# Inverting the softmax sums on VectorE directly from PSUM, in four pieces per pass, in the attention stage of a hybrid attention and mixture-of-experts layer

### What is the reference?

```python
def one_block(args):                       # latent attention, 8 heads, 1280 keys, 1024 queries
    qn_b, qrr_b, qr0_b = args
    s_nope = jnp.einsum('bqhd,bkhd->bhqk', qn_b, kn_all)
    s_rope = jnp.concatenate([jnp.einsum('bqhr,bkr->bhqk', qr0_b, kr_ctx),
                              jnp.einsum('bqhr,bkr->bhqk', qrr_b, kr_lat)], axis=-1)
    p = jax.nn.softmax((s_nope + s_rope).astype(jnp.float32) * ATTN_SCALE, axis=-1)
    return jnp.einsum('bhqk,bkhd->bqhd', p.astype(v_all.dtype), v_all)
```

### Which lines change?

The two small TensorE slots of a pass (four transposes of the sums, four that spread the inverse) go, with the three small operations that served them: the copy of the sums, the copy of the inverse (both ScalarE) and the reciprocal of 128x4 (VectorE). In their place VectorE inverts partitions 64 to 127 of the output bank into SBUF, 64x128 at a time, at steps 2, 4, 6 and 8 of the next pass, and the product stands at step 9 and no longer at step 8. After the last pass the four pieces come one after the other, ahead of the last product.

```diff
-SUM_AT, INV_AT = 4, 7
+INVERT_AT = (2, 4, 6, 8)
+OUTPUT_AT = 9
...
-    for g in range(PASSES):
-        at = NT * (g + 1)
-        steps[at + (SUM_AT if g + 1 < PASSES else LAG)].append((("sum", g), "a"))
-        steps[at + (INV_AT if g + 1 < PASSES else LAG)].append((("inv", g), "a"))
...
-                elif kind == "sum":
-                    pe.wait_ge(sums_kept, name[1] + 1)
-                    for u in range(4):
-                        mm = nc.tensor.transpose(o[:, u * ROPE:(u + 1) * ROPE], sums[VD:VD + ROPE, u * P:(u + 1) * P],
-                                                 ident[VD:VD + ROPE, VD:VD + ROPE])
-                elif kind == "inv":
-                    slot_cleared(pe, ("sum", name[1]))
-                    for u in range(4):
-                        mm = nc.tensor.transpose(o[0:VD, u * P:(u + 1) * P], inv_sum[:, u:u + 1].to_broadcast([P, VD]), ident)
...
-                if kind == "inv":
-                    if name[1] >= 1:
-                        act.wait_ge(O_kept, name[1])
-                    ins = nc.scalar.copy(sums[0:VD, :], o[0:VD, :])
...
-            def keep_sums(g):
-
-                act.wait_ge(values_done, NT * (g + 1))
-                nc.scalar.copy(sums[VD:VD + ROPE, :], bank(BANK_O[g % 2])[VD:VD + ROPE, :]).then_inc(sums_kept, 1)
...
-                elif kind == "sum":
-                    ins = nc.vector.reciprocal(inv_sum[:, :], o[:, 0:4 * ROPE:ROPE])
...
+            def invert(g, u):
+
+                o, cols = bank(BANK_O[g % 2]), slice(u * P, (u + 1) * P)
+                dve.wait_ge(values_done, NT * (g + 1))
+                if g >= 1:
+                    dve.wait_ge(O_kept, g)
+                nc.vector.reciprocal(inverse[0:VD, cols], o[VD:P, cols]).then_inc(inverted, 1)
+
             def keep_output(g):
...
-                slot_cleared(dve, ("inv", g))
+                dve.wait_ge(inverted, 4 * (g + 1))
...
-                                        o[0:VD, :], sums[0:VD, :], ALU.mult).then_inc(O_kept, 1)
+                                        o[0:VD, :], inverse[0:VD, :], ALU.mult).then_inc(O_kept, 1)
...
-                if t == INV_AT + 1 and g >= 1:
+                if t in INVERT_AT and g >= 1 and s < STEPS:
+                    invert(g - 1, INVERT_AT.index(t))
+                if t == OUTPUT_AT and g >= 1:
                     keep_output(g - 1)
...
+            for u in range(4):
+                invert(PASSES - 1, u)
             keep_output(PASSES - 1)
```

More of the change, by code:

```diff
@@ L312, in build @@
         prob_hi = [rounded["prob_parts"][:, 512 * n:512 * (n + 1)] for n in (3, 4)] + [part(O_FREE, 512)]
-        sums = cut(O_FREE + 512, 512)
+        inverse = cut(O_FREE + 512, 512)
         wout = cut(OF, KD * D, KD)
@@ L376, in build @@
         top = sb("top", [P, 2, 8])
-        inv_sum = sb("inv_sum", [P, 4])
         warm = sb("warm", [P, 1])
@@ L418, in build @@
         cleared = {"a": sem("cleared_a"), "b": sem("cleared_b")}
-        sums_kept, O_kept = sem("sums_kept"), sem("O_kept")
+        inverted, O_kept = sem("inverted"), sem("O_kept")
         rope_ready, odd_rope = sem("rope_ready"), sem("odd_rope")
@@ L1429, in evac @@
                     return
-                if kind == "inv":
-                    if name[1] >= 1:
-                        act.wait_ge(O_kept, name[1])
-                    ins = nc.scalar.copy(sums[0:VD, :], o[0:VD, :])
-                elif kind == "shift":
+                if kind == "shift":
                     p, half = (name[1] // 2) % 2, name[1] % 2
@@ L1546, in _ @@
                     exp(s)
[L1547 to L1551, removed]
                 if s % (2 * NT) == VALUES_AT and s < STEPS - 2 * NT:
@@ L1554, in _ @@
                 for name, b in named:
-                    if name[0] in SPLIT or (b == "a" and name[0] not in ("shift", "sum")):
+                    if name[0] in SPLIT or (b == "a" and name[0] != "shift"):
                         evac(name, b)
@@ L1810, in _ @@
                 for name, b in named:
-                    if (b == "b" and name[0] not in SPLIT) or name[0] == "sum":
+                    if b == "b" and name[0] not in SPLIT:
                         evac(name, b)
```

### Where does the old version spend its time?

How to read it: one execution, slowest core, us unless ns; L and a number is a source line. 1 busy time by engine, 2 the same in 40 slices (tenths; PEclk the granted TensorE clock), 3 DMA queues, 4 the chain that set the end, 5 groups by cost and what they waited for, 6 DMA issues and landing times.

```text
span 1518.7 us, 22694 instructions
## 1 busy us (share of the span) xinstructions
PE 1388.8 (91%) x7589; PEld 1034.3 (68%) x7590; DVE 873.3 (58%) x1635; ACT 532.7 (35%) x1017; POOL 471.3 (31%) x586
## 2 busy tenths in 40 slices
PE   4999987999999989999999899999999999999950
PEld 1546554766777766444435788898988989989950
DVE  5279786677576783254348455445455454454446
ACT  0300235777777767121120233223233223232212
POOL 1000259323242322234400233333333333333327
PEclk9999997999999999999999999999999999999985
DMA  9844310000000011611243699959799798884453
GB/s 321 297 139 139 111 32 0 1 1 1 0 1 28 3 40 49 222 42 42 78 181 121 230 347 344 277 131 294 201 344 287 214 291 226 250 257 102 97 149 155
DMA packets 133221, 229.49 MB, mean 151 GB/s; under 512 B 6285, under 2 KB 100870, under 8 KB 133126
## 3 DMA queue, kind: packets, MB, share of 16 engines
q1 hardware_dynamic: 117302, 170.67, 32.3%
q0 software_dynamic: 15872, 58.20, 16.3%
HBM read 187.96 MB, written 42.47 MB: 152 GB/s over the span
## 4 chain that ended last, share of the span: by engine, by line
PE 55%; DMA 22%; DVE 10%; ACT 4%; issue 4%; POOL 3%; DVEq 1%; SPq 1%; POOLq 0%; ACTq 0%
DMA acc_rows<-arena,id_out 20%; PE psum L700 9%; PE psum L591 6%; PE psum L711 4%; PE psum L615 4%; PE psum L1189 4%; PE psum L1206 3%; PE psum L1382 2%; PE psum L1342 2%; PE psum L1366 2%; PE psum L1385 2%; PE psum L1367 2%; PE psum L1368 2%; PE psum L1383 2%; DVE arena L972 2%
## 5 line engine op out<-in xcount | busy, mean ns | idle before, releaser
L700 PEld LDWEIGHTS psum<-arena 128*128 128x128 f32 x2560 | 292.2, 193 | 12.6 <-issue 9.1
L700 PE MATMUL psum<-arena 128*128 128x128 f32 x2560 | 295.5, 277 | 4.7 <-issue 3.0
L972 DVE SCALAR_TENSOR_TENSOR arena<-psum,w_now,gates 128x512 f32<-128x512 f32 x108 | 76.1, 746 | 189.3 <-DMA acc_rows<-arena,id_out 169.7
L711 PE MATMUL psum<-parts 128*128 128x512 f32 x648 | 163.5, 401 | 15.3 <-DVE parts L965 15.3
L763 ACT ACTIVATE arena<-psum 128x128 f32<-128x128 f32 x108 | 30.0, 278 | 350.7 <-PE psum L700 350.7
L711 PEld LDWEIGHTS psum<-parts 128*128 128x128 f32 x648 | 118.7, 190 | 42.0 <-DVE parts L965 18.9
L1521 ACT ACTIVATE arena<-psum 128x512 f32<-128x512 f32 x160 | 95.6, 597 | 81.2 <-PE psum L1368 77.5
L1053 POOL DMA_INDIRECT acc_rows<-arena,id_out x54 | 107.4, 1988 | 27.2 <-issue 27.2
L591 PE MATMUL psum<-arena 128*128 128x512 f32 x256 | 112.8, 600 | 1.5 <-DVE arena L1787 1.5
L1946 POOL TENSOR_TENSOR prob_parts<-arena,prob_parts 128x512 fp32r<-128x512 f32 x43 | 60.6, 1410 | 158.9 <-ACT prob_parts L1523 158.9
L743 ACT ACTIVATE arena<-psum,mod 128x128 f32<-128x128 f32 x220 | 82.9, 457 | 59.7 <-PE psum L681 59.7
(11 more groups left out here) (287 smaller groups left out, 2391.7 us busy)
## 6 DMA issues: line engine op xcount, KB each, us to landing
arena<-in_exp_wg SPq DMA_DIRECT2D x24, 1024.0 KB, 9.0
arena<-in_exp_wu SPq DMA_DIRECT2D x24, 1024.0 KB, 12.5
arena<-in_exp_wd SPq DMA_DIRECT2D x24, 1024.0 KB, 15.5
arena<-in_ada_w SPq DMA_DIRECT2D x19, 1024.0 KB, 5.2
arena_b<-in_exp_wg SPq DMA_DIRECT2D x8, 1024.0 KB, 9.1
arena_b<-in_exp_wu SPq DMA_DIRECT2D x8, 1024.0 KB, 13.0
arena_b<-in_exp_wd SPq DMA_DIRECT2D x8, 1024.0 KB, 16.2
arena_b<-in_ada_w SPq DMA_DIRECT2D x5, 1024.0 KB, 12.4
```

The costliest lines, as they stand in the source:

```text
L700: mm = nc.tensor.matmul(bank(f, P, m * P), w[:, k, f * P:(f + 1) * P], xeT[:, k, :], start=k == 0, stop=k == KD - 1)
L711: mm = nc.tensor.matmul(bank(4 + h), a[:, k, :], w[:, k, HALVES[h]], start=k == 0 and term == 0, stop=k == 1 and term == 2)
L972: ins = stt(ye[:, HALVES[h]], bank(4 + h), w_now[:, 0:1], gates[:, 1, HALVES[h]], ALU.mult, ALU.mult)
```

### What were the times without the change?

| what | before |
| --- | --- |
| median of 3 runs | 1516.96 us |
| the profiled execution's own time | 1520.69 us |
| its span | 1518.7 us |
| TensorE busy, matmuls | 1388.8 us, 91% |
| VectorE busy | 873.3 us, 58% |
| ScalarE busy | 532.7 us, 35% |
| GpSimd busy | 471.3 us, 31% |
| L1253, transposes of the sums | 64, first at 275.9 us, last at 613.4 us |
| L1787, product with the inverse | 16, 680 ns each |

### Faster or slower?

New time over old: 1.0035, so close to no change.

| | before | after |
| --- | --- | --- |
| median | 1518.73 us, 21 runs (1511.53 to 1525.2) | 1523.91 us, 21 runs (1519.6 to 1530.04) |
| ratio | | 1.0035, 95% interval 1.0021 to 1.0048 |
| span of the profiled execution | 1518.7 us | 1525.8 us |
| TensorE busy, matmuls | 1388.8 us | 1378.7 us |
| VectorE busy | 873.3 us | 935.7 us |

The change makes the kernel slower by 5.2 us, a small difference that is clear of the noise (0.2 to 0.5%). TensorE has 10 us less to do, VectorE 62 us more.

What follows compares the result with a forecast made beforehand. TensorE was taken to bound the attention passes. Terms of -15 (slots removed), +4 (new waits), +2 (convolution's last stretch) and +1.5 us (end) gave about -7.5 us, so 1509.5 us, range 1500 to 1522.

Steps and rivals of the forecast that it cites:

- TensorE sets the pace in the passes: Attention passes: TensorE is busy 22.59 of 23.00 us in one pass, so work taken from its order shortens the pass.
- The two small groups of matmuls that go: Two small TensorE slots, 0.43 and 0.60 us, about 1.0 us per pass; over fifteen passes 15 us off.
- A piece takes 1.05 us: VectorE's reciprocal of 128 elements per partition, carried on from 4 and 8 elements: 1.05 us each, 4.2 us a pass.
- New waits: In the passes, late pieces on in-order VectorE delay a rounded block for TensorE's third value matmul: 0.3 us a pass, 4 us.
- The stretch with the convolution's last work: VectorE is already busy 20.86 of 24 us there, and the pieces push it over: 2 us more.
- the end: From last value matmul to projection: four pieces and the product take about 5.2 us against 3.65 us, 1.5 us more.
- The counter-case named beside the forecast: VectorE's idle time is mostly waiting: fifteen passes each 1.4 us longer, 1538 us; slower by over 0.5% given 0.16.

### Why was the prediction wrong?

The forecast was a gain of 7.5 us, to 1509.5 us; the change lost 5.2 us.

The main cause: the four reciprocals of 64x128, 0.96 us each, bring VectorE to where TensorE waits for it. With these pieces cut to 4 elements a partition the kernel took 1509.05 us, 10.5 us less than before the change; at full length it takes 1523.91 us. Pieces of the same length added alone to the kernel before cost 15.9 us. With 27 convolution steps of 1.29 us taken off VectorE in both kernels the same change gains 12.2 us (1518.25 to 1506.04 us).

Step by step:

- *TensorE sets the pace in the passes.* This held for the kernel before: with VectorE relieved of the convolution steps it took 1518.25 us, and so gained nothing. It was no longer so after the change. TensorE was idle 16.4 us in the attention stretch before and 32.1 us after.
- *The two small groups of matmuls that go are worth 1.0 us a pass, 15 us in all.* TensorE's busy time fell by 15.3 to 15.7 us in the two pairs of traces where its clock was alike, so the size of the removed work was right. It turned into 12.2 us of time with the convolution steps off VectorE, and into 10.5 us with short pieces and the convolution steps in place: even there TensorE's idle time rose by 7.9 us. That a faster TensorE asks VectorE for the same work in less time is the likely reason; it was not tested by itself.
- *A piece takes 1.05 us.* It took 0.956 us. Carrying a rate from 4 and 8 elements to 128 was good enough.
- *New waits cost 0.3 us a pass, 4 us in all.* This is the step that failed. TensorE's waits for VectorE between 243 and 610 us rose from 10.6 to 24.9 us in one execution of each kernel, by 14.3 us, more than three times that sum. In time, the length of the pieces cost 14.9 us (64x128 against 64x4, the attention's end among it), where all charges together, for the passes, the stretch with the convolution's last work and the end, were 7.5 us. The forecast set some 21 us of VectorE's work against a pass of 22 and let it fit. Two things were wrong with that. It was read from a window of 23 us that lies across two passes, and passes are unlike: the short one from 449.10 us has 18.99 us of TensorE's work in 19.40 us, so by an estimate from these rows, with 1.0 us taken from TensorE's work and 3.6 us added to VectorE's 15.85 us (four pieces of 0.956 us, less the old reciprocal), VectorE has 19.5 us to do and TensorE 18.0 us; after the change this pass took 20.80 us. And VectorE cannot use all of its idle time, much of which is waiting: before the change it waited 85.0 us for ScalarE and 31.9 us for TensorE between 243 and 610 us. Its idle time in the attention stretch fell from 123.0 to 67.0 us, and with those 67 us left TensorE already stood waiting for it.
- *Nothing was charged for the clock.* In the trace after, the granted clock fell to half four times between 254 and 611 us, and once before, 1.7 us of full-speed work each. Each of the five came at the end of a wait of TensorE for VectorE of 1.5 to 2.1 us, or within 1.5 us of it. The Trainium skill, "TensorE: Matmul & The Clock Gate", section "What's actually happening", has two states, 1.2 and 2.4 GHz; the trace agrees, with matmuls of 128x512 listed at 0.63 us in such a stretch and at 0.40 us outside it. Over many runs, about half of the 5.2 us goes with the clock: its median is 0.971 where it was 0.973 or 0.974, and among runs of equal clock the kernel after is 2 to 3 us slower. That the new waits are what lowers the clock is argued from the order of events in the traces. Where the change gains (1506.04 us), the median clock is 0.972, the same as in the kernel that it is held against.
- *The stretch with the convolution's last work costs 2 us, the end 1.5 us.* The pass with that work went from 25.9 to 26.5 us; with the 1.0 us that it was to save, that is a cost of 1.6 us. The end went from 3.65 to 4.30 us, a cost of 0.65 us. Four pieces in a row took 3.40 us, less than four times 0.956 us, and the product of 0.68 us follows them at once. Both charges were somewhat too high.

The counter-case named beside the forecast, that VectorE cannot use its idle time, was the right mechanism, but its size was too large: it had new waits of 2.4 us a pass against 1.0 us saved, and so 1538 us. The pieces cost about 1.1 us a pass when added alone (15.9 us over 15 passes). That the kernel with the pieces and without the saving took 1535.5 us, near that figure, is chance.

The piece ahead of a pass's last row maximum is not the cause by itself: with the last two pieces at steps 8 and 9, and none at step 6, the kernel took 1526.85 us. Nor does it help to move VectorE's work from short passes into long ones: with all these convolution steps in the even passes it took 1524.76 us. In both the wait moved to a pass's first row maximum (14.8 and 11.9 us in the traces). What stays open is whether some finer order of VectorE's work, step by step, would win the saving back; that was not tried.

### What carries over to other kernels?

Before work is moved from the engine that sets the pace to one that works in order beside it, ask how much the second engine's idle time is real room. Sum its work against the first engine's by step, not by pass or by stage, and do not count as free the idle time in which it waits for another engine's next result. Here VectorE was busy 67% of the attention stretch before and 82% after, and at 82% TensorE stood waiting for it. The same move cost 5 us, or gained 12 us once 35 us of other work were taken off VectorE. A quick way to tell is to take some other work off the second engine in both versions and see how the difference between them changes.

### What did the runs show of the hardware?

A reciprocal on VectorE took 184 ns for 4 elements a partition and 956 ns for 128, which is 6.2 ns an element ((956 - 184) / 124), whereas a product of 64x512 from the same bank took 680 ns in all. With 32 partitions in place of 64 the piece of 128 elements took 963 ns, so it is the elements per partition that count. Inverting the sums spread out over 64x512 is thus 3.8 us of VectorE's time a pass, and inverting one copy of them as 128x4 is 0.18 us.

VectorE's subtraction L1748, which has both inputs in SBUF, took 0.69 us as a rule and up to 1.78 us beside a GpSimd subtraction that had begun before it. The timelines of VectorE and GpSimd in the kernel after:

```profile
473.62 1.77 DVE L1748 TENSOR_TENSOR prob_parts<-arena,prob_parts 128x512 fp32r<-128x512 f32 x1
```

```profile
472.67 2.17 POOL L1929 TENSOR_TENSOR prob_parts<-arena,parts 128x512 fp32r<-128x512 f32 x1 [3.16 <-ACT parts L1506]
```

The Trainium skill, "SBUF — State Buffer", section "Who interferes with whom", says that a VectorE instruction with two SBUF inputs contends with a GpSimd instruction that reads SBUF, and that one with at most one SBUF input does not. The trace agrees: the pieces, which read PSUM, took 890 to 962 ns all 64 times (the one at 516.62 us ran beside a GpSimd subtraction and took 0.96 us). The order mattered here: where VectorE's subtraction began first it kept its 0.68 us, as at 515.91 us, and GpSimd's, begun at 516.02 us, took 1.72 us in place of the usual 1.3. VectorE's subtractions of this form rose from a mean of 722 to 775 ns with the change, 3.4 us more for VectorE (64 x 53 ns). Of all 96 of them, those that took over 1.05 us, each behind a GpSimd subtraction begun before, were 2 before and 8 after; what this costs in time was not tested.
